# Reordered first loads, layer change and last projections in a two-layer decoder trunk

## What was changed

It changes the order at the start, at the first block of layer 1 and at the end, and who does the last block's residual.

At the start one weight slice is issued ahead of the rows instead of several; the statistics of block 0 go row by row instead of in pairs; the other slices follow. At the layer change (k == NT) the last `mix` stands behind V 1, the first `out` behind V 2, the second behind H 0, and the load of the output weights behind S 2. In the last block, the `out` 3 of the block before stands behind the last `yh`; the last four use `psG` 0 to 2 and then `psO`; their square goes to `vbuf`, VectorE multiplies by the norm's weights (`pg`) and adds the scaled result to the residual (`pst`), and the store waits for VectorE.

```diff
-    st = [("ldp", -1, 0), ("ldp", 0, 0), ("ldp", 0, 1), ("ldp", 0, 2), ("ldp", 0, 3), ("w0", 0, 0), ("w0", 0, 1),
-          ("sq", -1, 0), ("var", -1, 0), ("pre", -1, 0), ("tr", -1, 0), ("w0", 0, 2)]
-    for h in range(2):
-        for u in (2 * h, 2 * h + 1):
-            st += [("sq", 0, u)]
-        st += [("var", 0, h), ("w0", 0, 3 + h)]
-        for u in (2 * h, 2 * h + 1):
-            st += [("pre", 0, u), ("tr", 0, u)]
+    st = [("ldp", -1, 0), ("ldp", 0, 0), ("ldp", 0, 1), ("ldp", 0, 2), ("ldp", 0, 3), ("w0", 0, 0),
+          ("sq", -1, 0), ("var", -1, 0), ("pre", -1, 0), ("tr", -1, 0)]
+    for u in range(4):
+        st += [("sq", 0, u), ("var", 0, u)]
+        if u > 0:
+            st += [("tr", 0, u - 1)]
+        st += [("pre", 0, u)]
+    st += [("plw", 0, 0), ("w0", 0, 1), ("w0", 0, 2), ("tr", 0, 3), ("w0", 0, 3), ("w0", 0, 4)]
...
-                st += [("plw", 0, 0), ("w0", 0, 5), ("w0", 0, 6)]
+                st += [("w0", 0, 5), ("w0", 0, 6)]
...
-            st += [("V", k, 0), ("vn", k, 0)] + prv0(("mix", 3)) + nxt(("sq", 0))
-            st += [("V", k, 1), ("vn", k, 1)] + nxt(("sq", 1))
-            st += [("out", p, 0), ("pvar", p, 0)] + nxt(("var", 0)) + [("pst", p, 0)] + mid1
+            st += [("V", k, 0), ("vn", k, 0)] + nxt(("sq", 0))
+            st += [("V", k, 1), ("vn", k, 1)] + prv0(("mix", 3)) + nxt(("sq", 1))
+            late = k == NT
+            out0 = [("out", p, 0), ("pvar", p, 0)] + nxt(("var", 0)) + [("pst", p, 0)] + mid1
+            out1 = [("out", p, 1), ("pvar", p, 1), ("pst", p, 1)] + mid2
+            st += out0 * (not late) + [("V", k, 2), ("vn", k, 2)] + out0 * late + nxt(("pre", 0))
+            st += [("V", k, 3), ("vn", k, 3)] + nxt(("pre", 1)) + out1 * (not late)
+            st += [("H", k, 0)] + out1 * late + [("S", k, 0), ("yh", k, 0)] + nxt(("tr", 0), ("sq", 2))
...
             if k == NT:
                 st += [("wout1", k, 0)]
-            st += [("V", k, 2), ("vn", k, 2)] + nxt(("pre", 0))
-            st += [("V", k, 3), ("vn", k, 3)] + nxt(("pre", 1))
-            st += [("out", p, 1), ("pvar", p, 1), ("pst", p, 1)] + mid2
-            st += [("H", k, 0), ("S", k, 0), ("yh", k, 0)] + nxt(("tr", 0), ("sq", 2))
...
-            st += [("out", p, 3), ("pvar", p, 3), ("pst", p, 3)]
+            st += [("out", p, 3), ("pvar", p, 3), ("pst", p, 3)] * (not last)
...
-    st += [("st", k - 1, 3), ("ldr", k, 2), ("ldr", k, 3)]
+    st += [("out", k - 1, 3), ("pvar", k - 1, 3), ("pst", k - 1, 3), ("st", k - 1, 3), ("ldr", k, 2), ("ldr", k, 3)]
     for u in range(4):
-        st += [("out", k, u), ("pvar", k, u), ("pst", k, u), ("st", k, u)]
+        st += [("out", k, u), ("pvar", k, u), ("pg", k, u), ("pst", k, u), ("st", k, u)]
...
-            return psO[:, :] if k < NB - 1 or u == 0 else psG[u - 1][:, :]
+            return psO[:, :] if k < NB - 1 or u == 3 else psG[u][:, :]
...
+                    if k == NB - 1:
+                        e.activation(out=vbuf[:, j, :], in_=pso(k, j), func=AF.Square,
+                                     accum_out=c_pss(k, j)).then_inc(a_po, 1)
+                        continue
...
+                elif kind == "pg":
+                    n = nOut["out", k, j]
+                    e.wait_ge(a_po, n)
+                    if j < 2:
+                        e.wait_ge(g_add, n - 2)
+                    else:
+                        e.wait_ge(d_to, n - 2)
+                    e.tensor_tensor(out=tmpo[n % 2][:, :], in0=pso(k, j), in1=gpo[:, l, :],
+                                    op=ALU.mult).then_inc(d_pg, 1)
+                elif kind == "pst" and k == NB - 1:
+                    n = nOut["out", k, j]
+                    x_in = row("ldr", k, j)
+                    e.wait_ge(*loaded("ldr", k, j))
+                    e.wait_ge(d_pg, j + 1)
+                    e.wait_ge(g_pr, n)
+                    e.scalar_tensor_tensor(out=x_in[:, :], in0=tmpo[n % 2][:, :], scalar=c_pr(k, j), in1=x_in[:, :],
+                                           op0=ALU.mult, op1=ALU.add).then_inc(d_to, 1)
...
                 if kind == "w0":
+                    if j == 1:
+                        e.wait_ge(*loaded("ldp", 0, 2))
+                    if j == 2:
+                        e.wait_ge(*loaded("ldp", 0, 3))
```

More of the change, by code:

```diff
@@ L123, in _order @@
             st += head
-            st += [("V", k, 0), ("vn", k, 0)] + prv0(("mix", 3)) + nxt(("sq", 0))
-            st += [("V", k, 1), ("vn", k, 1)] + nxt(("sq", 1))
-            st += [("out", p, 0), ("pvar", p, 0)] + nxt(("var", 0)) + [("pst", p, 0)] + mid1
+            st += [("V", k, 0), ("vn", k, 0)] + nxt(("sq", 0))
[6 more added lines that the diff above has]
+            st += [("H", k, 0)] + out1 * late + [("S", k, 0), ("yh", k, 0)] + nxt(("tr", 0), ("sq", 2))
+            st += [("S", k, 1), ("H", k, 1), ("yh", k, 1)] + nxt(("tr", 1), ("sq", 3))
+            st += [("S", k, 2), ("H", k, 2), ("yh", k, 2)] + nxt(("var", 1))
             if k == NT:
                 st += [("wout1", k, 0)]
-            st += [("V", k, 2), ("vn", k, 2)] + nxt(("pre", 0))
-            st += [("V", k, 3), ("vn", k, 3)] + nxt(("pre", 1))
-            st += [("out", p, 1), ("pvar", p, 1), ("pst", p, 1)] + mid2
-            st += [("H", k, 0), ("S", k, 0), ("yh", k, 0)] + nxt(("tr", 0), ("sq", 2))
-            st += [("S", k, 1), ("H", k, 1), ("yh", k, 1)] + nxt(("tr", 1), ("sq", 3))
-            st += [("S", k, 2), ("H", k, 2), ("yh", k, 2)] + nxt(("var", 1))
             st += [("out", p, 2), ("pvar", p, 2)] + nxt(("pre", 2)) + [("pst", p, 2)] + mid3
@@ L242, in build_nc @@
         d_var, d_xs, d_hT, d_halo, d_h, d_g, d_c1, d_c2, d_xh, d_sum, d_pool, d_edge, d_yb, d_bn, d_agg, d_lnv, \
-            d_nm, d_sv, d_uz, d_pv, d_to = [
+            d_nm, d_sv, d_uz, d_pv, d_to, d_pg = [
                 sem(n) for n in ("dve_var", "dve_xs", "dve_hT", "dve_halo", "dve_h", "dve_g", "dve_c1", "dve_c2",
                                  "dve_xh", "dve_sum", "dve_pool", "dve_edge", "dve_yb", "dve_bn", "dve_agg",
-                                 "dve_lnv", "dve_nm", "dve_sv", "dve_uz", "dve_pv", "dve_to")]
+                                 "dve_lnv", "dve_nm", "dve_sv", "dve_uz", "dve_pv", "dve_to", "dve_pg")]
         g_r, g_c0, g_ya, g_lr, g_yh, g_pr, g_add = [
@@ L277, in build_nc @@
         nXs = nSq
+        vcols = lambda k, j: (0, 1) if k < 0 else (j, j + 1) if k == 0 else (2 * j, 2 * j + 2)
+        var_of = lambda k, u: ("var", k, u if k == 0 else u // 2)
         parts = {"A": ("xa", "gc", "za", "gb"), "B": ("xp", "zp"), "mix": ("m",), "V": ("v0", "v1"), "H": ("z", "u"),
@@ L347, in _ @@
                     dst = (x1_d if layer_of(k) == 0 else out_d)[ti * T + u * 128:ti * T + u * 128 + 128, :]
-                    e.wait_ge(g_add, nOut["out", k, u])
+                    if k < NB - 1:
+                        e.wait_ge(g_add, nOut["out", k, u])
+                    else:
+                        e.wait_ge(d_to, nOut["out", k, u])
                     e.dma_start(out=dst, in_=row("ldr", k, u)[:, :]).then_inc(stored[s][0], 16)
@@ L472, in _ @@
                     l = layer_of(k)
-                    if k == NB - 1 and j > 0:
-                        for b in (2 * j - 2, 2 * j - 1):
+                    if k == NB - 1 and j < 3:
+                        for b in (2 * j, 2 * j + 1):
                             released(*units[max(n for n in range(len(units)) if n % 6 == b)])
                     elif nOut[s] > 1:
-                        e.wait_ge(d_to, nOut[s] - 1)
+                        e.wait_ge(d_to, nOut["out", NB - 2, 3] if k == NB - 1 else nOut[s] - 1)
                     if l == 0:
@@ L506, in _ @@
                     rows = HAL if k < 0 else 128
-                    e.wait_ge(g_r, nVar["var", k, j // 2])
+                    e.wait_ge(g_r, nVar[var_of(k, j)])
                     e.activation(out=xs[(nXs["sq", k, j] - 1) % 4][0:rows, 0:512], in_=row("ldp", k, j)[0:rows, 0:512],
@@ L570, in _ @@
                 if kind == "var":
[L571 to L574, removed]
+                    lo, hi = vcols(k, j)
+                    e.wait_ge(a_sq, nSq["sq", k, hi - 1])
+                    e.tensor_scalar(out=c_var(k, lo, hi), in0=c_ss(k, lo, hi), scalar1=1.0 / D, scalar2=EPS, op0=ALU.mult,
+                                    op1=ALU.add).then_inc(d_var, 1)
                 elif kind == "pre":
                     rows = HAL if k < 0 else 128
-                    e.wait_ge(g_r, nVar["var", k, j // 2])
+                    e.wait_ge(g_r, nVar[var_of(k, j)])
                     e.tensor_scalar(out=xs[(nXs["sq", k, j] - 1) % 4][0:rows, 512:1024],
@@ L732, in _ @@
                         e.wait_ge(s_cst, 16)
-                    n = 1 if k < 0 else 2
+                    lo, hi = vcols(k, j)
                     e.wait_ge(d_var, nVar[s])
-                    e.tensor_tensor(out=c_r(k, 2 * j, 2 * j + n), in0=c_var(k, 2 * j, 2 * j + n), in1=neghalf(n),
```

(3 more changed lines are left out.)

## What the kernel has to compute

```python
# x: (4, 8192, 1024) f32; per layer x = x + rmsnorm(mixer(rmsnorm(x)))
def even_layer(h, ...):                     # layer 0
    xa, gb, gc, za, xp, zp = split(h @ w_in)        # 1024 -> 6*512
    ya = gb * conv3(gc * xa) * silu(za)
    yb = (pool(xp) @ pool_w) * pool_scale * silu(zp) # trailing means over 2/4/8/16
    return concat([ya, yb]) @ w_out
def odd_layer(h, ...):                      # layer 1
    u, v, z = split(h @ w_in)                       # 1024 -> 3*1024
    v = layernorm(v)
    sv = einsum('hts,bnshc->bnthc', tril(w_s), chunks_of_128(v)) + b_s
    return (u * sv * silu(z)) @ w_out
```

## Where the time went without the edit

| | |
|---|---|
| time, median of 3 runs | 1022.92 us (1021.62 to 1045.37) |
| profiled execution: its time, and the span of its slowest core | 1022.24 us, 1020.7 us |
| spans of the 8 cores | 1017.9 to 1020.7 us |
| busy: PE, DVE, ACT, POOL | 947.7 (93%), 585.3 (57%), 338.2 (33%), 405.3 us (40%) |
| matmul groups of the projections in (L395), out (L487, both layers), V (L447) | 570.6, 218.5 and 114.7 us |
| queue of the weights (q0) | 16.91 MB written, 11.1% of 16 engines' span |
| queue of the rows (q1) | 103.03 MB, 30.1% |
| idle of GpSimd before L772 (residual) | 61.7 us |

### Profiler output for the unedited kernel

The page is one execution under the profiler, slowest core; times in us unless marked ns, Lnnn a source line. Parts: engine busy times, 40 slices in busy tenths (PEclk is TensorE's granted clock), DMA queues, the critical chain, the costliest instruction groups (busy, mean ns, idle before and its releaser), DMA issues.

```text
span 1020.7 us, 16112 instructions; the slowest of 8 cores (1017.9 to 1020.7 us)
## 1 busy us (share of the span) xinstructions
PE 947.7 (93%) x4907; PEld 452.5 (44%) x5004; DVE 585.3 (57%) x939; ACT 338.2 (33%) x588; POOL 405.3 (40%) x360
## 2 busy tenths in 40 slices
PE   0799999999999999999988999999999999999985
PEld 0344444444444444444434444444444444444442
DVE  2365686777767676676745455454545545454432
ACT  3143333233232423423224242523424252342211
POOL 2141434244243333425444344254434425443444
PEclk9999999999999999999999999999999999999998
DMA  8996332474323342332968324142322414230322
GB/s 174 232 161 151 122 97 72 145 139 141 113 82 105 104 144 64 124 124 73 221 146 205 100 76 148 67 146 74 137 100 77 146 68 144 75 127 28 124 71 96
DMA packets 37332, 120.98 MB, mean 119 GB/s; under 512 B 3824, under 2 KB 4080, under 8 KB 37120
## 3 DMA queue, kind: packets, MB, share of 16 engines
q1 hardware_dynamic: 28400, 103.03, 30.1%
q0 software_dynamic: 8848, 16.91, 11.1%
HBM read 103.28 MB, written 33.55 MB: 134 GB/s over the span
## 4 chain that ended last, share of the span: by engine, by line
PE 71%; DVE 14%; issue 8%; ACT 3%; POOL 2%; DMA 1%; DVEq 1%; POOLq 0%; SPq 0%; ACTq 0%
PE psG L395 37%; PE psO L487 20%; PE psG L447 10%; DVE tmpw L632 5%; DVE xs L578 3%; PE psG L409 2%; ACT tmpo L556 2%; DVE tmpo L716 2%; DMA ring<-x 1%; DVE tmpc L612 1%; DVE hT L586 1%; PE psG L460 1%; DVE pooled L639 1%; PE psG L437 1%; POOL small L766 1%
## 5 line engine op out<-in xcount | busy, mean ns | idle before, releaser
L395 PE MATMUL psG<-hT,Win 128*128 128x512 bf16 x2502 | 570.6, 381 | 10.3 <-DVE hT L586 6.9
L395 PEld LDWEIGHTS psG<-hT,Win 128*128 128x128 bf16 x2560 | 247.6, 98 | 293.5 <-issue 13.7
L772 POOL TENSOR_TENSOR ring<-ring,tmpo 128x1024 f32<-128x1024 f32 x64 | 157.9, 2467 | 61.7 <-DVE tmpo L716 60.2
L556 ACT ACTIVATE tmpo<-psO 128x1024 f32<-128x1024 f32 x61 | 62.4, 1023 | 207.0 <-PE psO L487 204.1
L487 PE MATMUL psO<-Wout,yT 128*128 128x512 bf16 x499 | 114.2, 379 | 0.6
L447 PE MATMUL psG<-Wv,hT 128*128 128x512 bf16 x510 | 114.7, 383 | 0.1
L766 POOL TENSOR_TENSOR small<-small,cstA 128x1 f32<-128x1 f32 x64 | 40.0, 624 | 174.8 <-DVE small L709 174.8
L709 DVE TENSOR_SCALAR small<-small 128x1 f32<-128x1 f32 x64 | 9.8, 154 | 171.2 <-ACT tmpo L556 170.7
L487 PE MATMUL psO<-Win,yT 128*128 128x512 bf16 x442 | 104.3, 383 | 3.6 <-POOL yT L761 2.5
L761 POOL TENSOR_TENSOR yT<-tmpa,tmps 128x512 bf16<-128x512 f32 x64 | 82.6, 1290 | 55.7 <-DVE tmps L678 40.2
L716 DVE SCALAR_TENSOR_TENSOR tmpo<-psO,small,gpo_sb 128x1024 f32<-128x1024 f32 x61 | 78.2, 1281 | 30.0 <-POOL small L766 30.0
(11 more groups left out here) (64 smaller groups left out, 710.3 us busy)
## 6 DMA issues: line engine op xcount, KB each, us to landing
ring<-x SPq DMA_DIRECT2D x128, 512.0 KB, 4.9
x<-ring SPq DMA_DIRECT2D x32, 512.0 KB, 3.0
out<-ring SPq DMA_DIRECT2D x32, 512.0 KB, 2.9
Win<-win POOLq DMA_DIRECT2D x12, 512.0 KB, 10.1
Win<-winz POOLq DMA_DIRECT2D x8, 512.0 KB, 14.7
Wout<-wout POOLq DMA_DIRECT2D x4, 512.0 KB, 20.8
Wv<-winv POOLq DMA_DIRECT2D x4, 512.0 KB, 16.6
Win<-wout POOLq DMA_DIRECT2D x4, 512.0 KB, 14.5
```

Source lines behind the costliest of these rows:

```text
L395: i = e.matmul(out=dst, lhsT=Win[:, slot, dk, :], rhs=rhs[:, dk, :], start=(dk == 0), stop=(dk == 7))
L556: e.activation(out=tmpo[nOut[s] % 2][:, :], in_=pso(k, j), func=AF.Square, accum_out=c_pss(k, j)).then_inc(a_po, 1)
L772: e.tensor_tensor(out=x_in[:, :], in0=x_in[:, :], in1=tmpo[n % 2][:, :], op=ALU.add).then_inc(g_add, 1)
```

## Forecast, written ahead of the run

TensorE, 93% busy, was taken to bound the kernel, so only its idle or slow stretches pay. Start 7, layer change 5.5 and tail 8.5 us sum to 21 us less: 1002 us, range 996 to 1010.

## Measured

Run time went down by 1.1%.

| | before | after |
|---|---|---|
| time, median | 1022.87 us | 1011.56 us |
| ratio, 95% interval | | 0.9891 (0.9868 to 0.9913) |
| profiled execution: time, span of the slowest core | 1022.24, 1020.7 us | 1010.73, 1009.2 us |
| PE busy | 947.7 us | 945.8 us |
| first full projection, core 0 | 31.70 us | 26.20 us |

The gain is 11.3 us where 21 were forecast, the time lies above the range, and at 1.1% the gain is too small to count as faster. Ratios use the fast executions, those in which no die fell to a clearly lower clock, and on the chip of four of the runs one die was lower by about 0.01 even in these, in the kernel before too.

The account below looks back on a forecast made before the run.

Parts of the forecast that it names:

- The first projection: Start of block 0: squares, scale, transpose and copy row by row put the first projection near 21 to 23 us.
- Start: Start of the kernel: an earlier first projection, less new stalls in the first block, gives net 7 us less.
- The rows' arrival: Start of the kernel: with one weight slice ahead, the fourth row arrives at about 15 us.
- The stalls: First block: other weights, issued only from about 18 us, keep the DMA near full; 2 to 3 us of new stalls.
- The forecast's way to the other side: Late weights starve the first block, V 2's wait eats the layer change's gain: about 1024 us; same speed had 0.47.
- Layer change: First block of layer 1: V 1 and H 0 fill waits and clock loss of 8.4 us; net 5.5 us less.
- V 2's bank: Layer change: V 2 must wait for banks that VectorE, busy with pooling, frees late; lowers the gain to 5.5 us.
- Tail: End of the last block: a filled wait and a shorter residual chain together give 8.5 us less.
- the filled wait and its clock drop: Last block: the previous block's last projection fills the 2.48 us wait for the last gated yT; 4 us less.
- the chain behind the last matmul: After the last matmul: with the residual in one VectorE step, 9.2 us of steps shrink to about 4.6 us.

## Afterwards

### Why the prediction was right in two parts and wrong in the third

**The main cause of the result.** The changed kernel takes 1011.56 us instead of 1022.87, a ratio of 0.9891. By the traces of the profiled core it gains about 5.6 us at the layer change and 9 us in the tail, and loses 3.3 us at the start. The start was meant to bring time and costs it, since GpSimd, which walks its steps in order, issues the next six weight slices only from 22.5 us, behind the statistics of the last row. The 16 DMA engines, whose share of busy time was 1.07 between 15 and 20 us, now had 0.02 there. They had as much to move as before (87 us of busy time up to 100 us) and were idle for 8.9 us between 10 and 25 us. From 25 us on they were full, which made up part of it; about 5 us of the work moved behind 90 us (a share of 0.60 instead of 0.12 up to 100 us). TensorE asked for the weights 5.5 us earlier and got them later, and waited 5.0 us for slices of the input projection and 3.4 us for the output weights on one core, 6.2 to 8.6 us together on the eight. The first projection started 5.5 us earlier, and the first pooling matmul of block 1 came 4.3 us later. With slices 1 to 4 issued between the rows, without waiting for rows 2 and 3, and slices 7 to 9 right behind 5 and 6, all else the same, both waits were gone and the kernel took 1002.42 us, against 1012.12 for the changed kernel on the same chip.

**Start: forecast 7 us less, measured about 2 to 3 us more.** This step failed, and nearly alone accounts for the miss. In the traces the eight cores are 0.6 to 5.5 us behind at 500 us, 3.4 us in the median; with the old start put back alone the kernel was 1.6 to 2.0 us faster, by ratios whose intervals overlap (0.9874 against 0.9891 and 0.9894). The forecast had three terms.
- The rows' arrival, put at about 15 us, was about right: ScalarE waited for no load after the first full row, and the DMA share fell to 0.02 behind 15 us.
- The first projection was put at 21 to 23 us and came at 26.20. The single steps were priced right, but not their order: ScalarE squares a row only after it scaled the row before, which waits for VectorE and GpSimd, so a row takes 2.8 us. The last row's squares began at 19.72 us, not at about 15; the 6.5 us from there to the projection are as priced. The time was set by that chain, no longer by the loads.
- The stalls were put at 2 to 3 us and measured 8.4. The prediction said itself that the other weights would be issued only from about 18 us and that the DMA would then be full. The same chain moved the issue to 22.48 us, and the prediction didn't add up the two: the engines had a fixed 87 us to move and, in the kernel before, were done at about 91 us (share 0.27 from 91 to 92 us, then none) for an output projection at 96.97 us. Leaving them idle for 8.9 us more than used up those 6 us, once TensorE itself was 5.5 us earlier. The balance of core 0: 5.5 us of head start and 0.8 us of another wait that went, against 8.4 us of stalls and 3.2 us at a slower clock behind two of them (16 matmuls in 5.09 and in 5.30 instead of 3.6 us); the kernel before had lost 1.7 us at a slower clock elsewhere. That leaves 3.6 us, and the first pooling matmul of block 1 came at 104.08 instead of 100.42 us. The forecast's way to the other side, late weights that starve block 0 wait after wait, is what happened, near the 10 us that it named; only its second half, a layer change that gives nothing, did not.

The Trainium skill, DMA: Bandwidth & Descriptors, section "Anatomy of one DMA — SWDGE (gpsimd) path", says that DMA engines wait on no semaphore themselves: a wait is made by the sequencer that issues, ahead of dispatch. The trace agrees: the engines' share was 0.02 while six slices stood behind other steps in GpSimd's program.

Two other explanations fell. That the start brings its gain and the layer change or the tail hides a loss: with the start put back alone the ratio was 0.9874, not higher than the 0.9891 of the full change. That weights can't keep up with an earlier start however they are issued: with them issued in time the first pooling matmul of block 1 came at 93.6 us (median), 4.9 us before the kernel before. They only just keep up: one core of the eight still waited 0.24 us for the output weights.

**Layer change: forecast 5.5 us, measured 5.65 us in the traces.** Right, with its terms: of waits of 4.45 and 2.40 us and a clock drop only 1.00 us was left, and new waits for a bank of V 2, the v projection of the third row tile (1.49 us), and at the last pooled product (0.85 us) took a part back. V 2's bank was freed late as forecast, by ScalarE, which had to wait for VectorE's statistics behind the pooling. With the old order put back alone the ratio rose from 0.9891 to 0.9942, about 5.2 us.

**Tail: forecast 8.5 us, measured 9.15 us in the traces.** Right in both terms: 4 us were forecast for the filled wait and its clock drop and 4.15 found; 4.6 us for the chain behind the last matmul, and VectorE's last sum ends 4.16 us after it. With the old tail put back alone the kernel was 6.8 us slower (ratio 0.9956), by ratios whose intervals allow 9. Which of the two terms the missing 2 us would belong to stays open.

### What to carry to other kernels

When loads are reordered to start sooner, add up the busy time of the DMA engines up to the point where the last of the data is needed: if that is nearly the whole stretch (87 of 97 us here), idle time beyond the little that is left comes back as waits, and a head start uses up that room too. A load issued by an engine that also computes is issued when that engine's program reaches it, so put each issue between the small steps, as early as its buffer allows (about 0.74 us of GpSimd each here), and look at the engines' share by stretches of 5 us, not only at the waits. Steps behind the last matmul are worth shortening one by one, as nothing overlaps them: 5.0 us less of them were 5.0 us less between the last matmul and the end of the span here.

### What the runs showed of the hardware

- A wait of TensorE for data is often paid more than once here: behind 3.42 us of waiting for the output weights 16 matmuls took 5.30 us instead of 3.6, and behind 4.45 us at the old layer change 5.14 us. Behind waits of 1.00, 1.49 and 0.85 us at the new layer change they kept the pace of the higher clock (8 in 1.89, 15 in 3.61 us). It isn't so each time: behind a wait of 3.08 us for weights, with slices 1 to 4 issued between the rows, 16 matmuls took 3.61 us on core 5, and on core 0 5.17 us behind 2.60 us.
- One group of 48 matmuls took 12.17 us on core 0 and 10.52 us on the other seven cores of the kernel before, in the same execution. So 1.7 us between two cores can be the clock alone (0.83 granted from 80 to 90 us on core 0).
- The queue with the cast from f32 to bf16 takes 11.2% of 16 engines' span of 1009.2 us for 16.91 MB written, 6.7 us of all engines for each MB written; the queue of the plain rows takes 30.3% for 103.03 MB, 3.0 us for each MB. As bf16 has half the bytes of f32, the cast queue comes to 3.3 us for each MB read, close to the plain queue's 3.0. That the bytes read are what counts fits both figures, but no run tried it apart from other differences between the queues.
